# The second LayerNorm of a decoder layer: mean from row sums of the down weights, squares on ScalarE, z in two PSUM banks

## The chip, the cores and the metric

The kernel runs on the 8 cores of one Trainium2 chip. A core has TensorE (matmuls; PE), VectorE (DVE), ScalarE (ACT), GpSimd (POOL) and SyncE (SP, which here issues all DMAs). The metric is the device time in microseconds (us) of the slowest core. Matmul results go to PSUM, eight banks of 512 fp32 columns in 128 partitions; everything else lies in SBUF.

## What is computed

One decoder layer over 256 positions of width 1024, all in fp32. The part that matters here is the MLP and what follows it:

```python
D_MODEL, D_FF = 1024, 4096
def layer_norm(x, g, b):
    mu = jnp.mean(x, axis=-1, keepdims=True)
    var = jnp.mean(jnp.square(x - mu), axis=-1, keepdims=True)
    return (x - mu) * lax.rsqrt(var + LN_EPS) * g + b
...
x = layer_norm(DEEPNORM_ALPHA * x + mix, ln1_g, ln1_b)       # first LayerNorm
h = jnp.square(jax.nn.relu(x @ w_up + b_up))                 # (256, 4096)
h = h @ w_down + b_down                                      # (256, 1024)
x = layer_norm(DEEPNORM_ALPHA * x + h, ln2_g, ln2_b)         # second LayerNorm
```

`mix` is the output projection of attention and a gated linear recurrence; neither is touched.

## The kernel before

Each core computes the attention keys and values and the recurrence for the positions it needs, and then 32 positions of its own (`OWN`) through the output projection, both LayerNorms and the MLP. All weights are streamed from HBM in 46 chunks of 1 MB, (128, 2048) fp32, through a ring of 17 slots (`ring`, `slot(n)`, semaphores `slot_in`). SyncE issues them in order; a chunk waits for the one 17 places ahead of it in the ring to be used (`used`). Chunks 14 to 29 are `w_up`, chunks 30 to 45 `w_down`. The down chunks go into slots that the up projection frees; nothing is loaded over them.

The order on every engine is the order in which the code is written; engines wait for one another by semaphores. Rows are laid out so that all 128 partitions work: for 32 positions, partition group `g` (of `G` = 4, 32 partitions each) holds columns `g * 256` to `(g + 1) * 256` of the 1024. So a row of the down projection is spread over four groups of `QW` = 256 columns, and a mean over 1024 columns needs a sum along 256 columns and one over the four groups. The latter is a matmul with `mean_w`, a 128 x 128 matrix with 1/1024 where row and column belong to the same position.

The down projection runs over `f` = 0 to 31, blocks of 128 of the 4096 hidden channels, two to a chunk. `down(f)` issues four matmuls, one for each group, whose stationary operand is `h_t` (128 x 32) and whose moving operand is 256 columns of the chunk; all accumulate in `bank[1]`. An fp32 matmul is two passes, so two records of the profile. The last chunk (f = 30, 31) is loaded in four pieces: f = 30 whole (`last_in[0]`), and f = 31 in column ranges of 128, 64 and 64 per group (`LAST`, `last_in[1]` to `[3]`), each with matmuls of its own. Ahead of f = 0, `start_from_residual` puts the residual (less its own mean, `res2`) into `bank[1]`, so that after f = 31 the bank holds z, whose mean is then that of the down projection alone.

After some f (`WARM`: 23 to 27 and 29) `keep_busy` issues 3 or 6 transposes (L437) whose result nobody reads.

After the last matmul (L417) of f = 31 the end runs on VectorE, with a small matmul between: `bn_stats` over 256 columns (L680), `bn_aggr` (L682), mean to mean square (L684), matmul with `quarter_w` over the four groups (L458, `bank[2]`), a copy (L687), the negative variance (L689), then (z - mean) * gain (L691) beside the square root on ScalarE (L534), the reciprocal (L694) and the last step with the bias (L697), which writes `y`. SyncE sends `y` out (L204).

The first LayerNorm (L641 to L660) takes another way: the sum comes from an accumulator of VectorE (L641), the squares from one of ScalarE (L525), and one-column matmuls with `mean_w` (L379, L381, L383) sum over the groups.

## Time and profile before

| | us |
|---|---|
| time of the kernel, median of 2 runs (163.1 to 163.57) | 163.34 |
| own time of the profiled execution | 164.82 |
| its span (core 0, the slowest; 159.0 to 163.0 over the cores) | 163.0 |
| TensorE matmul busy | 124.1 (76%) |
| VectorE busy | 32.2 (20%) |
| ScalarE busy | 29.6 (18%) |
| moved by DMA | 49.87 MB, 306 GB/s |

The span goes from the first to the last instruction of a core; the execution's own time has 1.8 us more around it. PEclk is the TensorE clock that the throttle granted: 0.5 is 1.2 GHz, the lower of two levels; the upper (2.4 GHz) shows as 1.0, or as 0.81 on cores 0 and 1 of this execution. An "x8" is eight records; four matmuls of four column groups run beside one another.

### The profile page before, as it was taken

What the parts mean: (1) busy time and instruction counts of PE and PEld (TensorE: products, weight loads), DVE (VectorE), ACT (ScalarE), POOL (GpSimd) and SP (SyncE); (2) the same over time, 40 slices, a digit from 0 to 9 for tenths busy, and PEclk for the clock granted to TensorE, in tenths of its full rate; (3) what the DMA queues carried; (4) which work ended last, traced back from release to release, by engine and by line L of the source; (5) the groups of instructions that cost most, each with busy time, mean ns of one, the idle gap of its engine ahead of it and who ended that gap; (6) DMA issues with size and microseconds to landing.
All of it is one profiled execution on the core that took longest, in us unless ns stands there. A gap on an engine that the chain in (4) does not pass through costs nothing.

```text
span 163.0 us, 2081 instructions; the slowest of 8 cores (159.0 to 163.0 us)
## 1 busy us (share of the span) xinstructions
PE 124.1 (76%) x897; PEld 65.4 (40%) x897; DVE 32.2 (20%) x89; ACT 29.6 (18%) x56; POOL 6.1 (4%) x22
## 2 busy tenths in 40 slices
PE   0039999999999899999399993469657644768971
PEld 0027868378888444475222210023212111213440
DVE  0006049910031396020600300040000000000023
ACT  3000020510799707080200010000100000000000
POOL 7000600000000000000000000000000000000000
PEclk9999999959999999999858887555755555555685
DMA  5999999999999999999999999999999999999500
GB/s 147 275 315 307 312 350 326 336 348 314 342 362 330 328 306 352 336 328 338 342 324 328 350 328 340 334 344 336 320 330 352 326 352 340 322 338 273 176 7 32
DMA packets 7649, 49.87 MB, mean 306 GB/s; under 512 B 980, under 2 KB 1364, under 8 KB 1748
## 3 DMA queue, kind: packets, MB, share of 16 engines
q1 hardware_dynamic: 7640, 49.74, 92.5%
q8 instruction: 7, 0.11, 0.4%
q14 instruction: 2, 0.02, 0.1%
HBM read 49.60 MB, written 0.13 MB: 305 GB/s over the span
## 4 chain that ended last, share of the span: by engine, by line
PE 48%; DMA 45%; SPq 3%; DVE 2%; issue 1%; ACT 0%
DMA ring<-w_dn_dram 22%; PE bank L259 20%; DMA ring<-w_up_dram 18%; PE bank L325 9%; DMA xt<-xt_dram 6%; PE bank L417 4%; PE bank L252 3%; SPq L200 3%; PE bank L305 2%; PE bank L437 2%; PE bank L372 2%; PE bank L292 2%; PE bank L394 1%; PE bank L359 1%; PE bank L339 1%
## 5 line engine op out<-in xcount | busy, mean ns | idle before, releaser
L259 PE MATMUL bank<-xt,ring 128*128 128x256 f32 x128 | 32.9, 421 | 10.9 <-DMA xt<-xt_dram 10.9
L417 PE MATMUL bank<-ring,decay 128*32 128x256 f32 (+2 forms) x272 | 28.8, 567 | 13.2 <-DMA ring<-w_dn_dram 13.1
L259 PEld LDWEIGHTS bank<-xt,ring 128*128 128x128 f32 x128 | 27.0, 213 | 16.9 <-DMA xt<-xt_dram 10.9
L394 PE MATMUL bank<-ring,root 128*32 128x512 f32 x128 | 20.4, 782 | 5.6 <-DMA ring<-w_up_dram 5.0
L417 PEld LDWEIGHTS bank<-ring,decay 128*32 128x32 f32 x272 | 9.5, 148 | 29.5 <-DMA ring<-w_dn_dram 19.7
L325 PE MATMUL bank<-ring,xt 128*128 128x512 f32 x32 | 14.2, 595 | 0.0
L394 PEld LDWEIGHTS bank<-ring,root 128*32 128x32 f32 x128 | 4.0, 130 | 19.7 <-DMA ring<-w_up_dram 10.1
L680 DVE BATCH_NORM_STATS2 part_stats<-bank 128x6 f32<-128x256 f32 x1 | 0.4, 433 | 48.2 <-PE bank L417 48.2
L325 PEld LDWEIGHTS bank<-ring,xt 128*128 128x128 f32 x32 | 5.9, 191 | 7.1 <-issue 7.1
L534 ACT ACTIVATE dev<-neg_var,eps 128x1 f32<-128x1 f32 x1 | 0.3, 295 | 43.9 <-DVE neg_var L689 43.9
L532 ACT COPY decay<-bank 128x512 f32<-128x512 f32 x2 | 1.2, 585 | 33.2 <-PE bank L401 33.2
L668 DVE TENSOR_TENSOR gate_r<-bank,spread 128x512 f32<-128x512 f32 x2 | 1.4, 692 | 25.4 <-PE bank L394 25.4
L581 DVE SCALAR_TENSOR_TENSOR xc<-xrp,par,xc 128x256 f32<-128x256 f32 x12 | 5.8, 485 | 0.4
L437 PE MATMUL bank<-ident 128*128 128x128 f32 x21 | 5.0, 370 | 0.0
L252 PE MATMUL bank<-ring,spread_w 4*128 4x512 f32 x10 | 4.8, 608 | 0.0
L437 PEld LDWEIGHTS bank<-ident 128*128 128x128 f32 x21 | 2.9, 178 | 4.2 <-issue 4.2
L475 ACT COPY xrp<-bank 128x256 f32<-128x256 f32 x4 | 1.5, 373 | 14.1 <-PE bank L259 14.1
L305 PE MATMUL bank<-ring,xt 128*32 128x128 f32 x128 | 3.9, 274 | 0.0
L597 DVE TENSOR_TENSOR gate_i<-gate_i,xc 128x1024 f32<-128x1024 f32 x1 | 1.2, 1226 | 13.4 <-ACT gate_i L490 13.4
L305 PEld LDWEIGHTS bank<-ring,xt 128*32 128x32 f32 x128 | 3.4, 110 | 1.1 <-issue 1.1
L372 PE MATMUL bank<-ring,cat 128*32 128x256 f32 x64 | 3.7, 380 | 0.0
L292 PE MATMUL bank<-xc,gate_w 128*128 128x256 f32 x16 | 3.6, 379 | 0.0
(129 smaller groups left out, 81.7 us busy)
## 6 DMA issues: line engine op xcount, KB each, us to landing
ring<-w_up_dram SPq DMA_DIRECT2D x16, 1024.0 KB, 27.7
ring<-w_dn_dram SPq DMA_DIRECT2D x15, 1024.0 KB, 34.8
ring<-w_in_dram SPq DMA_DIRECT2D x10, 1024.0 KB, 21.5
ring<-w_out_dram SPq DMA_DIRECT2D x4, 1024.0 KB, 35.1
xt<-xt_dram SPq DMA_DIRECT2D x1, 1024.0 KB, 9.6
ring<-w_dn_dram SPq DMA_DIRECT2D x1, 512.0 KB, 31.0
prob<-gates_dram SPq DMA_DIRECT2D x1, 256.0 KB, 12.8
ring<-w_dn_dram SPq DMA_DIRECT2D x1, 256.0 KB, 29.2
```

Source lines behind the costliest of these rows:

```text
L200: sy.dma_start(slot(n), src).then_inc(slot_in[n % RING], 16)
L252: pe.matmul(bank[2 + n][:, :], spread_w[:, :], rows[:, 512 * n:512 * (n + 1)], start=True, stop=True).then_inc(spread_ok, 1)
L259: i = pe.matmul(dst, w[:, j % 2, k, :], xt[:, k, :], start=k == 0, stop=k == KT - 1)
L292: i = pe.matmul(bank[(0, 1, 6, 7)[j]][:, n * SEQ:(n + 1) * SEQ], gate_w[:, n, j, :], xc[:, j * SEQ:(j + 1) * SEQ], start=True, stop=True)
L305: i = pe.matmul(dst[g * OWN:(g + 1) * OWN, 0:P], xt[:, k, FIRST_OWN:], w[:, k % 4, g * P:(g + 1) * P], start=k == 0, stop=k == KT - 1)
L325: i = pe.matmul(bank[4 + s][:, :], xt[:, k, s * P:(s + 1) * P], w[:, k % 4, :], start=k == 0, stop=k == KT - 1)
L339: i = pe.matmul(bank[2 + n][g * OWN:(g + 1) * OWN, 0:SEQ], qt[:, h, :], kt[:, h // 2, :], start=True, stop=True)
L372: i = pe.matmul(bank[3][g * OWN:(g + 1) * OWN, 0:QW], cat[:, k, :], w[:, n % 2, g * QW:(g + 1) * QW], start=n == 0, stop=n == KT - 1)
L394: i = pe.matmul(bank[4 + u][g * OWN:(g + 1) * OWN, :], x1_t[:, k % 2, (k // 2) * OWN:(k // 2 + 1) * OWN], w[:, g, :], start=k == 0, stop=k ...
L417: i = pe.matmul(bank[1][g * OWN:(g + 1) * OWN, a:c], h_t[:, u, b, g0 * OWN:(g0 + 1) * OWN], w[:, G * a + g * (c - a):G * a + (g + 1) * (c ...
L437: pe.transpose(bank[7][:, 0:P], ident[:, :], ident[:, :])
L581: V.scalar_tensor_tensor(dst, xrp[:, j, t:t + SEQ], par[:, c:c + 1], bias_t[:, j, :] if t == 0 else dst, ALU.mult, ALU.add).then_inc(conv_ ...
```

## The change

z is kept in two banks: columns 0 to 127 of each group in `bank[1]`, 128 to 255 in `bank[0]` (`HZ` = 128), and `down(f)` issues eight matmuls of 128 columns instead of four of 256. The mean no longer comes from z. VectorE sums each row of the down weights over all 1024 columns and divides by 1024 (`sum_weights`, a `tensor_scalar` with `accum_out`, its product written to `w_scaled`, which nobody reads), once per f and for f = 31 in the three pieces of `LAST`, where each piece starts from the sum before it. TensorE multiplies `h_t` with this column (`add_mean`, four matmuls of one column per f, into `bank[4]`), one f behind `down`. When z is complete, ScalarE squares each half from its bank with an accumulator (`z_sq`), two one-column matmuls with `mean_w` add the halves and groups in `bank[2]`, in which epsilon already lies from a matmul ahead of f = 0, and the square root takes the negative square of the mean (`neg_sq`) as its bias. The normalising product is done in two halves. `quarter_w`, `bn_stats`, `bn_aggr` and the copy are gone.

```diff
--- before.py
+++ after.py
@@ -37,6 +37,7 @@
 JT = LRU_W // P
 QW = D // G
 UB = FF // (G * 512)
+HZ = QW // 2
 LAST = [(0, QW // 2), (QW // 2, QW * 3 // 4), (QW * 3 // 4, QW)]
 CHUNK = 2048
 RING = 17
@@ -103,13 +104,15 @@
         z, scaled = (kt[:, 2 * n:2 * n + 2, :] for n in range(2))
         row_sum, neg_local, mean, off, off_sq, sq_sum, dev, r_dev = (
             sb(n, [P, 2]) for n in ("row_sum", "neg_local", "mean", "off", "off_sq", "sq_sum", "dev", "r_dev"))
-        base_sum, base_mean, neg_var = (sb(n, [P, 1]) for n in ("base_sum", "base_mean", "neg_var"))
-        part_stats, quarter, quarter_w = sb("part_stats", [P, 6]), sb("quarter", [P, 2]), sb("quarter_w", [P, P])
-        whole = sb("whole", [P, 2])
+        base_sum, base_mean = (sb(n, [P, 1]) for n in ("base_sum", "base_mean"))
+        w_sums = sb("w_sums", [P, FF // P + len(LAST) - 1])
+        z_sq, neg_sq, eps_part = sb("z_sq", [P, 2]), sb("neg_sq", [P, 1]), sb("eps_part", [P, 1])
         eps, warm = sb("eps", [P, 1]), sb("warm", [P, 1])
 
         x1, res2, squares, x1_t = (root[:, n * QW:(n + 1) * QW] for n in range(4))
         x1_t = x1_t.rearrange("p (b c) -> p b c", b=2)
+
+        w_scaled = xc
 
         h_in, h_rows = (t[:, :].rearrange("p (u c) -> p u c", u=UB) for t in (gate_r, gate_i))
         h_t = decay[:, :].rearrange("p (u b c) -> p u b c", u=UB, b=4)
@@ -142,11 +145,9 @@
         dev_ok, r_dev_ok, scaled_ok, ln_ok = sem("dev_ok"), sem("r_dev_ok"), sem("scaled_ok"), sem("ln_ok")
         x1t_ok, x1t_out, res2_ok = sem("x1t_ok"), sem("x1t_out"), sem("res2_ok")
         base_ok, base_out, res2_c_ok = sem("base_ok"), sem("base_out"), sem("res2_c_ok")
-        down_ok, part_ok, quarter_ok, moment_ok, quarter_w_ok = (
-            sem("down_ok"), sem("part_ok"), sem("quarter_ok"), sem("moment_ok"), sem("quarter_w_ok"))
-        whole_ok = sem("whole_ok")
-        y_mean_ok, neg_var_ok, y_scaled_ok, y_dev_ok, y_r_ok, y_ok = (
-            sem("y_mean_ok"), sem("neg_var_ok"), sem("y_scaled_ok"), sem("y_dev_ok"), sem("y_r_ok"), sem("y_ok"))
+        z_ok, w_sum_ok, z_sq_ok = (sem("z_ok0"), sem("z_ok1")), sem("w_sum_ok"), sem("z_sq_ok")
+        z_mean_ok, z_sq_mean_ok, neg_sq_ok = sem("z_mean_ok"), sem("z_sq_mean_ok"), sem("neg_sq_ok")
+        y_scaled_ok, y_dev_ok, y_r_ok, y_ok = sem("y_scaled_ok"), sem("y_dev_ok"), sem("y_r_ok"), sem("y_ok")
         h_in_ok, h_ok, ht_ok, ht_out = sem("h_in_ok"), sem("h_ok"), sem("ht_ok"), sem("ht_out")
 
 
@@ -219,6 +220,7 @@
             GP.memset(xrp[:, :, 0:TAPS - 1], 0.0).then_inc(zeros_ok, 1)
             GP.memset(qt[:, :, :], 0.0).then_inc(zeros_ok, 1)
             GP.memset(eps[:, :], LN_EPS).then_inc(zeros_ok, 1)
+            GP.memset(eps_part[:, :], LN_EPS * D / G).then_inc(zeros_ok, 1)
             GP.memset(ident[:, :], 0.0).then_inc(ident_ok, 1)
             pool.wait_ge(ident_ok, 1)
             GP.affine_select(out=ident[:, :], in_=ident[:, :], compare_op=ALU.not_equal, fill=1.0, base=0,
@@ -241,8 +243,6 @@
                 pool.wait_ge(mean_w_ok, n + 1)
                 GP.affine_select(out=mean_w[:, :], in_=mean_w[:, :], compare_op=ALU.not_equal, fill=1.0 / D,
                                  base=-OWN * n, pattern=[[0, G], [-1, OWN]], channel_multiplier=1).then_inc(mean_w_ok, 1)
-            pool.wait_ge(mean_w_ok, G + 1)
-            GP.tensor_scalar(quarter_w[:, :], mean_w[:, :], float(QW), None, ALU.mult).then_inc(quarter_w_ok, 1)
 
 
         @block.tensor
@@ -410,17 +410,35 @@
                     pe.wait_ge(*arrived(n))
                 w = slot(n)[:, (f % 2) * D:(f % 2 + 1) * D]
                 u, g0, b = f // 16, f // 4 % 4, f % 4
-                for m, (a, c) in enumerate(LAST if last else [(0, QW)]):
-                    if m > 0:
+                for m, (a, c) in enumerate(LAST if last else [(0, HZ), (HZ, QW)]):
+                    if last and m > 0:
                         pe.wait_ge(last_in[1 + m], 16)
+                    half = a // HZ
                     for g in range(G):
-                        i = pe.matmul(bank[1][g * OWN:(g + 1) * OWN, a:c], h_t[:, u, b, g0 * OWN:(g0 + 1) * OWN],
-                                      w[:, G * a + g * (c - a):G * a + (g + 1) * (c - a)], start=False,
-                                      stop=last and c == QW)
+                        first = G * a + g * (c - a) if last else g * QW + a
+                        i = pe.matmul(bank[1 - half][g * OWN:(g + 1) * OWN, a - half * HZ:c - half * HZ],
+                                      h_t[:, u, b, g0 * OWN:(g0 + 1) * OWN], w[:, first:first + c - a], start=False,
+                                      stop=last and c in (HZ, QW))
+                    if last and c in (HZ, QW):
+                        i.then_inc(z_ok[half], 1)
+                    if last and m == 0:
+                        add_mean(f - 1)
+                if f % 2 == 1 and not last:
+                    i.then_inc(down_used, 1)
+                if f > 0 and not last:
+                    add_mean(f - 1)
+
+            def add_mean(f):
+
+                last = f == FF // P - 1
+                sums = f + len(LAST) - 1 if last else f
+                u, g0, b = f // 16, f // 4 % 4, f % 4
+                pe.wait_ge(w_sum_ok, sums + 1)
+                for g in range(G):
+                    i = pe.matmul(bank[4][g * OWN:(g + 1) * OWN, 0:1], h_t[:, u, b, g0 * OWN:(g0 + 1) * OWN],
+                                  w_sums[:, sums:sums + 1], start=f == 0, stop=last)
                 if last:
-                    i.then_inc(down_ok, 1)
-                elif f % 2 == 1:
-                    i.then_inc(down_used, 1)
+                    i.then_inc(z_mean_ok, 1)
 
             def start_from_residual():
 
@@ -429,7 +447,9 @@
                 pe.wait_ge(res2_c_ok, 1)
                 for g in range(G):
                     r = slice(g * OWN, (g + 1) * OWN)
-                    pe.matmul(bank[1][r, 0:QW], ident[:, r], res2[:, :], start=True, stop=False)
+                    for half in range(2):
+                        pe.matmul(bank[1 - half][r, 0:HZ], ident[:, r], res2[:, half * HZ:(half + 1) * HZ], start=True,
+                                  stop=False)
 
             def keep_busy(times):
 
@@ -443,8 +463,9 @@
                 up(1, k)
                 if k == 2:
                     turn_h(0)
-            pe.wait_ge(quarter_w_ok, 1)
             start_from_residual()
+            pe.wait_ge(zeros_ok, 4)
+            pe.matmul(bank[2][:, 0:1], mean_w[:, :], eps_part[:, :], start=True, stop=False)
             pe.wait_ge(ht_out, 1)
             for f in range(FF // P):
                 if f == 4:
@@ -454,8 +475,11 @@
                 down(f)
                 keep_busy(WARM.get(f, 0))
 
-            pe.wait_ge(moment_ok, 1)
-            pe.matmul(bank[2][:, 0:2], quarter_w[:, :], quarter[:, :], start=True, stop=True).then_inc(y_mean_ok, 1)
+            add_mean(FF // P - 1)
+            for half in range(2):
+                pe.wait_ge(z_sq_ok, half + 1)
+                i = pe.matmul(bank[2][:, 0:1], mean_w[:, :], z_sq[:, half:half + 1], start=False, stop=half == 1)
+            i.then_inc(z_sq_mean_ok, 1)
 
 
         @block.scalar
@@ -530,8 +554,13 @@
             for u in range(UB):
                 act.wait_ge(ht_ok, u + 1)
                 nc.scalar.copy(h_t[:, u, :, :], bank[6 + u][:, :].rearrange("p (b c) -> p b c", b=4)).then_inc(ht_out, 1)
-            act.wait_ge(neg_var_ok, 1)
-            A(dev[:, 1:2], neg_var[:, :], ACT.Sqrt, bias=eps[:, :], scale=-1.0).then_inc(y_dev_ok, 1)
+            for half in range(2):
+                act.wait_ge(z_ok[half], 1)
+                A(squares[:, half * HZ:(half + 1) * HZ], bank[1 - half][:, 0:HZ], ACT.Square,
+                  accum_out=z_sq[:, half:half + 1]).then_inc(z_sq_ok, 1)
+            act.wait_ge(z_sq_mean_ok, 1)
+            act.wait_ge(neg_sq_ok, 1)
+            A(dev[:, 1:2], bank[2][:, 0:1], ACT.Sqrt, bias=neg_sq[:, :]).then_inc(y_dev_ok, 1)
 
 
         @block.vector
@@ -676,24 +705,37 @@
             V.tensor_scalar(res2[:, :], res2[:, :], base_mean[:, :], None, ALU.subtract).then_inc(res2_c_ok, 1)
 
 
-            dve.wait_ge(down_ok, 1)
-            V.bn_stats(part_stats[:, :], bank[1][:, 0:QW]).then_inc(part_ok, 1)
-            dve.wait_ge(part_ok, 1)
-            V.bn_aggr(quarter[:, :], part_stats[:, :]).then_inc(quarter_ok, 1)
-            dve.wait_ge(quarter_ok, 1)
-            V.scalar_tensor_tensor(quarter[:, 1:2], quarter[:, 0:1], quarter[:, 0:1], quarter[:, 1:2], ALU.mult,
-                                   ALU.add).then_inc(moment_ok, 1)
-            dve.wait_ge(y_mean_ok, 1)
-            V.tensor_copy(whole[:, :], bank[2][:, 0:2]).then_inc(whole_ok, 1)
-            dve.wait_ge(whole_ok, 1)
-            V.scalar_tensor_tensor(neg_var[:, :], whole[:, 0:1], whole[:, 0:1], whole[:, 1:2], ALU.mult,
-                                   ALU.subtract).then_inc(neg_var_ok, 1)
-            V.scalar_tensor_tensor(scaled[:, 1, :], bank[1][:, 0:QW], whole[:, 0:1], spread[:, R_G2:R_G2 + QW],
-                                   ALU.subtract, ALU.mult).then_inc(y_scaled_ok, 1)
+            def sum_weights(f, first, end, n, before):
+
+                if n > 0:
+                    dve.wait_ge(w_sum_ok, n)
+                V.tensor_scalar(w_scaled[:, 0:end - first], slot(DN0 + f // 2)[:, first:end], 1.0 / D, before, ALU.mult,
+                                ALU.add, accum_out=w_sums[:, n:n + 1]).then_inc(w_sum_ok, 1)
+
+            for f in range(FF // P - 1):
+                if f == FF // P - 2:
+                    dve.wait_ge(last_in[0], 16)
+                elif f % 2 == 0:
+                    dve.wait_ge(*arrived(DN0 + f // 2))
+                sum_weights(f, f % 2 * D, (f % 2 + 1) * D, f, 0.0)
+            for m, (a, c) in enumerate(LAST):
+                n = FF // P - 1 + m
+                dve.wait_ge(last_in[1 + m], 16)
+                sum_weights(FF // P - 1, D + G * a, D + G * c, n, w_sums[:, n - 1:n] if m > 0 else 0.0)
+
+            dve.wait_ge(z_mean_ok, 1)
+            V.tensor_scalar(neg_sq[:, :], bank[4][:, 0:1], bank[4][:, 0:1], -1.0, ALU.mult,
+                            ALU.mult).then_inc(neg_sq_ok, 1)
+            for half in range(2):
+                c = slice(half * HZ, (half + 1) * HZ)
+                dve.wait_ge(z_sq_ok, half + 1)
+                V.scalar_tensor_tensor(scaled[:, 1, c], bank[1 - half][:, 0:HZ], bank[4][:, 0:1],
+                                       spread[:, R_G2 + half * HZ:R_G2 + (half + 1) * HZ], ALU.subtract,
+                                       ALU.mult).then_inc(y_scaled_ok, 1)
             dve.wait_ge(y_dev_ok, 1)
             V.reciprocal(r_dev[:, 1:2], dev[:, 1:2]).then_inc(y_r_ok, 1)
             dve.wait_ge(y_r_ok, 1)
-            dve.wait_ge(y_scaled_ok, 1)
+            dve.wait_ge(y_scaled_ok, 2)
             V.scalar_tensor_tensor(y[:, :], scaled[:, 1, :], r_dev[:, 1:2], spread[:, R_B2:R_B2 + QW], ALU.mult,
                                    ALU.add).then_inc(y_ok, 1)
```

On TensorE, the end of the down projection, from the transposes ahead of f = 30 to the first matmul behind f = 31 (`ring` is a down chunk, `decay` holds `h_t`). Before:

```order
L437 MATMUL bank<-ident 128x128 x3
L417 MATMUL bank<-ring,decay 32x256 [waits last_in0]
L417 MATMUL bank<-ring,decay 32x256 x3
L417 MATMUL bank<-ring,decay 32x128 [waits last_in1]
L417 MATMUL bank<-ring,decay 32x128 x3
L417 MATMUL bank<-ring,decay 32x64 [waits last_in2]
L417 MATMUL bank<-ring,decay 32x64 x3
L417 MATMUL bank<-ring,decay 32x64 [waits last_in3]
L417 MATMUL bank<-ring,decay 32x64 x3
L458 MATMUL bank<-quarter,quarter_w 128x2 [waits moment_ok]
```

and now, from f = 30 to the last piece of f = 31:

```order
L419 MATMUL bank<-ring,decay 32x128 [waits last_in0]
L419 MATMUL bank<-ring,decay 32x128 x7
L438 MATMUL bank<-w_sums,decay 32x1 [waits w_sum_ok]
L438 MATMUL bank<-w_sums,decay 32x1 x3
L419 MATMUL bank<-ring,decay 32x128 [waits last_in1]
L419 MATMUL bank<-ring,decay 32x128 x3
L438 MATMUL bank<-w_sums,decay 32x1 [waits w_sum_ok]
L438 MATMUL bank<-w_sums,decay 32x1 x3
L419 MATMUL bank<-ring,decay 32x64 [waits last_in2]
L419 MATMUL bank<-ring,decay 32x64 x3
L419 MATMUL bank<-ring,decay 32x64 [waits last_in3]
L419 MATMUL bank<-ring,decay 32x64 x3
```

Behind each group of down matmuls stands one of the mean for the f before, which waits for VectorE's sum; the last two pieces of f = 31 stand behind that of f = 30.

On VectorE, from the last step of the residual to the end of the program. Before:

```order
L676 TENSOR_SCALAR root<-root,base_mean 128x256 [waits base_out]
L680 BN_STATS part_stats<-bank 128x6 [waits down_ok]
L682 BN_AGGR quarter<-part_stats 128x2 [waits part_ok]
L684 SCALAR_TENSOR_TENSOR quarter<-quarter 128x1 [waits quarter_ok]
L687 COPY whole<-bank 128x2 [waits y_mean_ok]
L689 SCALAR_TENSOR_TENSOR neg_var<-whole 128x1 [waits whole_ok]
L691 SCALAR_TENSOR_TENSOR kt<-bank,whole,spread 128x256
L694 RECIPROCAL r_dev<-dev 128x1 [waits y_dev_ok]
L697 SCALAR_TENSOR_TENSOR y<-kt,r_dev,spread 128x256 [waits y_scaled_ok,y_r_ok]
```

and now the last rows, from the sum of f = 29 on (28 more sums and the one of f = 28 stand ahead of them, behind the same step of the residual):

```order
L712 TENSOR_SCALAR xc,w_sums<-ring 128x1024 [waits w_sum_ok]
L712 TENSOR_SCALAR xc,w_sums<-ring 128x1024 [waits w_sum_ok,last_in0]
L712 TENSOR_SCALAR xc,w_sums<-ring 128x512 [waits w_sum_ok,last_in1]
L712 TENSOR_SCALAR xc,w_sums<-ring,w_sums 128x256 [waits w_sum_ok,last_in2]
L712 TENSOR_SCALAR xc,w_sums<-ring,w_sums 128x256 [waits w_sum_ok,last_in3]
L727 TENSOR_SCALAR neg_sq<-bank 128x1 [waits z_mean_ok]
L732 SCALAR_TENSOR_TENSOR kt<-bank,spread 128x128 [waits z_sq_ok] x2
L736 RECIPROCAL r_dev<-dev 128x1 [waits y_dev_ok]
L739 SCALAR_TENSOR_TENSOR y<-kt,r_dev,spread 128x256 [waits y_scaled_ok,y_r_ok]
```

The statistics behind the last matmul have gone, and the sums stand in VectorE's queue ahead of the negative square and the normalising.

## Rows read from the trace of the kernel before

**Rows 1.** the page: TensorE clock in 40 slices of 4.08 us; chain by engine

```profile
PEclk9999999959999999999858887555755555555685
...
PE 48%; DMA 45%; SPq 3%; DVE 2%; issue 1%; ACT 0%
```

**Rows 2.** cores: span and mean granted clock, the slowest

```profile
core 0: 163.0 us, clock 0.787
```

**Rows 3.** the chain in order of time, core 0: start us, us, what

```profile
148.07 1.08 PE bank L417 x8
...
155.00 1.19 PE bank L417 x16
...
156.74 1.24 PE bank L417 x32
...
158.00 0.44 DVE part_stats L680
...
160.40 0.48 DVE y L697
```

**Rows 4.** stretches of 1 us, core 0: busy by engine; last clock, DMA share, GB/s

```profile
151.00:152.00 1.00, 1.00 (x7) 0.63 (x11) 0.00 (x0) 0.00 (x0) 0.00 (x0) 0.50 0.74 253
152.00:153.00 1.00, 1.00 (x10) 0.23 (x3) 0.00 (x0) 0.00 (x0) 0.00 (x0) 0.59 0.67 252
```

**Rows 5.** issues of the chunk with f = 28, 29 (L200) and of the last four pieces (L198)

```profile
L200 SPq DMA_DIRECT2D ring<-w_dn_dram x1: 7692/7692/7692, 116.3 to 116.3; - x1
...
DMA to landing us min/median/max: 37.5/37.5/37.5
...
L198 SPq DMA_DIRECT2D ring<-w_dn_dram x4: 2450/2828/2947, 124.0 to 132.3; - x4
...
DMA to landing us min/median/max: 24.1/27.9/31.0
```

**Rows 6.** TensorE in order of time, two chunks of the steady part, core 0

```profile
128.32 1.94 PE L417 MATMUL bank<-ring,decay 128*32 128x256 f32 x16 [1.19 <-DMA ring<-w_dn_dram]
131.82 1.94 PE L417 MATMUL bank<-ring,decay 128*32 128x256 f32 x16 [1.56 <-DMA ring<-w_dn_dram]
```

**Rows 7.** one-column matmuls of the first LayerNorm in order of time

```profile
78.92 0.43 PE L381 MATMUL bank<-sq_sum,mean_w 128*128 128x1 f32 x2 [0.40 <-ACT root L525]
...
79.21 0.41 PE L383 MATMUL bank<-off_sq,mean_w 128*128 128x1 f32 x2
```

**Rows 8.** VectorE by form, then the accumulating instruction in order of time

```profile
L599 DVE SCALAR_TENSOR_TENSOR root<-gate_r,root 128x1024 f32<-128x1024 f32 x1 | 1.2, 1224 | 4.7 <-ACT gate_r L502 4.7
...
L601 DVE TENSOR_SCALAR root<-root 128x1024 f32<-128x1024 f32 x1 | 0.7, 693 | 0.0
...
77.55 0.42 DVE L641 SCALAR_TENSOR_TENSOR kt<-xq,bank 128x256 f32<-128x256 f32 x1 [3.41 <-PE bank L372]
77.89 0.08 DVE L641 DVE_READ_ACCUMULATOR kt<-xq,bank 128x1 f32 x1
...
78.08 0.15 DVE L645 TENSOR_SCALAR neg_local<-row_sum 128x1 f32<-128x1 f32 x1
```

**Rows 9.** the first LayerNorm's chain in order of time, core 0

```profile
78.27 0.51 ACT L525 ACTIVATE root<-kt,neg_local 128x256 f32<-128x256 f32 x1 [4.71 <-DVE neg_local L645]
...
78.69 0.19 ACT L525 ACTIVATION_READ_ACCUMULATOR root<-kt,neg_local 128x1 f32 x1
...
79.66 0.26 ACT L527 ACTIVATE dev<-bank,eps 128x1 f32<-128x1 f32 x1 [0.79 <-PE bank L383]
80.02 0.16 DVE L658 RECIPROCAL r_dev<-dev 128x1 f32<-128x1 f32 x1 [0.45 <-ACT dev L527]
80.22 0.48 DVE L660 SCALAR_TENSOR_TENSOR root<-kt,r_dev,spread 128x256 f32<-128x256 f32 x1
```

**Rows 10.** ScalarE by form, 128 columns from PSUM

```profile
L506 ACT ACTIVATE q_rows<-bank 128x128 f32<-128x128 f32 x1 | 0.3, 278 | 0.6 <-PE bank L305 0.6
```

## The prediction

> **What bounds the kernel now.** I read the page first. The chain that ended last is split between TensorE (PE) and the transfers [rows 1]: most of the 163.0 us goes into fetching weights, and the change moves no byte. So the question is confined to the end of the program. The chain in order of time says who is late there [rows 3]. On core 0, the slowest [rows 2], the last wait for a down chunk ends at 148.07 (f = 24). From there to the last down matmul PE is never idle: it ends at 156.74 + 1.24 = 157.98. Then follow one after another the statistics on VectorE (DVE), a small matmul, and the normalisation; `y` is there at 160.40 + 0.48 = 160.88. The output transfer and the end take the other 2.1 us of the span.
>
> The landings say how far behind the data PE is. The chunk with f = 28 and 29 is issued at 116.3 and lands 37.5 us later, at 153.8; the four pieces of the last chunk are issued from 124.0 to 132.3 and land from 155.0 (124.0 + 31.0) to 156.4 (132.3 + 24.1) [rows 5]. PE starts f = 28 at 155.00 and f = 30 at 156.74: in core 0's tail it is bound by its own work, one or two microseconds behind the data. Its clock is part of that: granted 0.50 (1.2 GHz) in 151 to 152, and it rises to the upper level only within 152 to 153 [rows 4]; the page shows 0.8 for the next slice [rows 1]. A row of f takes 1.08 us before that and 1.19 / 2 = 0.60 after it.
>
> **Part 1, the end behind the last matmul.** Before: 157.98 to 160.88, so 2.9 us. After, ScalarE (ACT) squares the second half (the first half is squared under the last matmuls), PE adds it, ACT takes the root, DVE the reciprocal and the last step. The first LayerNorm has just that sequence [rows 9]: PE begins 0.65 after the ACT operation starts (78.27 to 78.92) with 256 columns. With 128 columns from PSUM the same kind of operation takes 0.28 [rows 10] in place of 0.51, the accumulator read 0.19 [rows 9]; I take 0.50 from the last matmul to the small one. That one takes 0.43 [rows 7], the root 0.26, then 0.10 of gap (79.92 to 80.02), 0.16, 0.04 and the last step 0.48 [rows 9], with gaps of 0.04 ahead of root and matmul: 2.05 us. This part gains 0.87 us, if the mean is there in time. The new normalising in two halves lies on DVE between the square and the root, each half some 0.35 (0.48 less 128 columns at 1.05 ns, below), under 0.5 + 0.26 + 0.1 of other work; nothing is left of it on the path.
>
> **Part 2, what PE gets in its tail.** Splitting 256 columns into two banks doubles the records, not the columns. The last two f make 32 records in 1.24 us, the two before them 16 in 1.19 [rows 3]: 16 extra records cost 0.05, and 8 per f some 0.03. I take nothing.
> The row of the mean is another matter: per f four more matmuls of one column, each two passes with weights of its own, and hardly a column under which the loading could hide. The trace of before has no such group. Its nearest rows are the one-column matmuls of the first LayerNorm: L381 and L383 start 0.29 apart for two passes [rows 7], with as many weight columns (128) as the four groups here together, at the upper clock [rows 1]. The lower end is the 0.03 of covered records. I take 0.22 at the upper clock, near that row, since one of the two loads can go under the matmul ahead, and 0.35 at 0.50 (times 0.81 / 0.5). Between chunks there is room for it: in the steady part PE works 1.94 us for a chunk and idles 1.2 to 1.6 [rows 6], and two such groups take 0.7. In the tail there is none. Eight of them stand between 148.07 and the last down matmul: three under the low clock, 3 x 0.35 = 1.05, which pushes as much work behind the rise of the clock, where it takes 1.05 x 0.62 = 0.65; five at 0.22 = 1.10. Together 1.75, between 0.25 (all at the lower end) and 2.3 (at 0.29). The last down matmul ends at 157.98 + 1.75 = 159.7, and `y` at 159.7 + 2.05 = 161.8, against 160.88: **0.9 slower**, with 160.3 and 162.4 as its ends.
>
> **Part 3, the sums on DVE.** Each f costs a pass of DVE over 1024 weight columns with an accumulator, in order, each behind a wait for the one ahead. Of the price the trace gives two bounds: 0.69 for the plain TENSOR_SCALAR of 1024 columns (L601), 1.22 for a form of the same size with two inputs (L599) [rows 8]. The one form with an accumulator, L641, took 0.42 for 256 columns, which is on the line of L599 ((1.22 - 0.42) / 768 = 1.05 ns a column), though it has two inputs as well. From its start to the next instruction's start are 0.53 [rows 8], so the accumulator read and the wait add 0.11. I take 1.33 per f, as an accumulator is what L641 and the sum share; the lower bound is 0.80. By the Trainium skill (VectorE: DVE Perf Modes, "The perf-mode tier table") an fp32 tensor_scalar from SBUF does two elements a cycle and a reduction only one; L601 and L641 agree with the two halves of that, and the sum is both at once. By the first half of the rule it would be 0.80 here, by the second 1.33.
> At 1.33 DVE keeps pace with the chunks in the steady part (2.7 us of the 3.3 that a chunk takes: from 128.32 [rows 6] to 148.07 [rows 3] there are six), but not with the end, where data for 2 f lands at 153.8 and all the rest by 156.4 [rows 5]. Three full sums (3 x 1.33), one of 512 columns (0.42 + 256 x 0.00105 + 0.11 = 0.80) and two of 256 (2 x 0.53) end at 153.8 + 5.86 = 159.7. Behind them stand the last mean matmul with its hops (0.45), the negative square (0.2), the two halves of the normalising (0.7), the reciprocal (0.2) and the last step (0.5): 161.75. So DVE comes to the **same end as PE**; each alone gives 0.9 slower. At 0.80 a sum this path is 2 us shorter and hidden.
> In PE's queue the last two pieces (`bank[0]`) stand behind the mean of f = 30, whose sum is ready at 153.8 + 4.0 = 157.8: no later than PE gets there, at no cost.
>
> **The rest** costs nothing. The fifth residual step splits like the others; the epsilon's matmul comes at 110, where PE then has 2 us in hand; the memset on GpSimd is one of many some 100 us ahead of its use; SyncE's queue is the same, since no chunk is loaded over a down chunk, so DVE's late reading holds no transfer back.
>
> **The sum.** 161.8 for 160.88 on core 0. The run takes the latest of eight cores and the later of two paths, so I add nothing for luck: +0.9 on a span of 163.0 and an own time of 164.8, that is about 165.7 for a profiled execution, and on the median of 163.34: **164.3 us**, between 163.0 and 165.3 by the ends of parts 2 and 3 (a little of the mean's upper end, and one core's landing later than another's).
>
> **Rivals.**
> *The sums are cheap and PE's rows nearly so.* Then the shorter end shows. At 0.80 a sum DVE is hidden; at the lower price PE ends at 158.2 and `y` at 160.3: -0.6. If moreover the busier PE gets the upper clock earlier, PE waits for the last landing at 156.4 instead, needs 0.3 for the last piece and 2.05 behind it: 158.8, so -2.1, and 161.2 us. For it: PE works 1.94 of some 3.3 us now [rows 6], and would work 2.6. Against it: the row of the accumulator, and that both must hold. 161.2 to 162.9, chance 0.18.
> *The clock does not rise in the tail* (the one that ends slower). On core 0 it rises behind a stretch in which PE was busy throughout [rows 4]. The mean groups put up to 0.35 of every 2 us into that stretch in which hardly a column passes, and from 156 on PE may wait for DVE. If the rise fails, the 5.3 us from 152.7 to 157.98 take 8.0 to 8.5 at 0.50, and eight groups 2.8: the last matmul ends near 163.7, `y` near 165.8, 4.9 late: 168.2. It decides from the point where the rise comes 2 us or more later than now: each microsecond of delay costs some 0.6. Chance 0.12.
> *DVE falls behind all along.* From 1.65 us a sum (half of the 3.3 per chunk) the sums of 32 f, begun at 110, end later whatever the landings; at 1.8 they end near 110 + 31 x 1.8 + 1.3 = 167, 7 late. Against it: no row of this kind is longer than 1.22. Chance 0.04.
> **Chances.** Likeliest case 0.66, of which most lies in 163.4 to 165.3. Under 2% (3.3 us) this kernel's measurement hardly tells a change from none. Faster by over 2% (below 160.1) needs more than the best case above: 0.03. Slower by over 2% (above 166.6) are the clock rival and the slow DVE: 0.15. Within: 0.82. For 8 in 10 the range leaves out those and the lowest tip of the first rival: 161.7 to 166.7.
>
> **What would show it.** In the profile of the changed kernel: (1) the sums' rows, 1.2 and an accumulator read of 0.08 against 0.7; (2) L438: how far apart the down matmuls around it start, 0.2 at the upper clock; (3) from the last L419 to `y` 2.05 us; (4) in the chain both L438 and the sum stand near the end, and if the sum waits last, the small matmul follows directly on it; (5) PEclk rising near 152 as before. I am wrong if the 128-column square with its read takes much over 0.5, if the mean's matmuls hide, or if the clock changes its time.

## The result and the profile after

The changed kernel is slower: 166.36 us against 163.43 (medians of 11 and 10 runs), ratio 1.018 (95% interval 1.015 to 1.021). Measured once more on another chip (experiment e11) it is 1.012 (1.008 to 1.016). So the change costs 1.2 to 1.8%, some 2 to 3 us, where 0.9 was forecast. 166.36 lies inside the range of 161.7 to 166.7, near its upper end, and above the 163.4 to 165.3 in which most of the likeliest case was to lie. The profiled execution has a span of 164.4 us on core 0 and an own time of 166.2.

The page of the changed kernel: VectorE's busy share and TensorE's clock in 40 slices, the chain by engine, and the groups of the down projection (columns: busy, mean ns, idle before).

```profile
DVE  0006049910021496021500300078688687756983
...
PEclk9999999959999999999757888655865555555586
...
DMA 46%; PE 41%; DVE 7%; SPq 3%; issue 1%; ACT 0%; DVEq 0%
...
L712 DVE TENSOR_SCALAR_CACHE_REDUCE xc<-ring 128x1024 f32<-128x1024 f32 (+1 forms) x32 | 38.5, 1203 | 10.8 <-DMA ring<-w_dn_dram 9.7
...
L419 PE MATMUL bank<-ring,decay 128*32 128x128 f32 (+1 forms) x520 | 29.8, 387 | 13.1 <-DMA ring<-w_dn_dram 13.1
...
L438 PEld LDWEIGHTS bank<-w_sums,decay 128*32 128x32 f32 x256 | 11.3, 159 | 1.3 <-DVE xc L712 0.6
```

TensorE's clock has much the pattern that it had [rows 1], but on this core the rise at the end comes at 155.7 instead of 152.7. VectorE is at 6 to 9 tenths for most of the down stage, and its share of the chain is 7% instead of 2% [rows 1]. The form of 1024 columns apart from the others:

```profile
L712 DVE TENSOR_SCALAR_CACHE_REDUCE xc<-ring 128x1024 f32<-128x1024 f32 x31 | 37.8, 1220 | 10.7 <-DMA ring<-w_dn_dram 9.7
```

A full sum takes 1.22 us, the upper of the two bounds [rows 8], under an operation name of its own (CACHE_REDUCE).

The chain that ended last on core 0 (start us, us, what) answers to [rows 3]:

```profile
149.12 1.24 DVE xc L712 x2
...
151.74 1.24 DVE xc L712 x2
...
154.35 1.24 DVE xc L712 x2
...
159.73 0.50 DVE xc L712 x2
...
160.27 0.25 PE bank L438 x8
160.52 0.64 PE bank L481 x4
...
161.68 0.48 DVE y L739
```

Where TensorE's matmuls stood in the chain before, VectorE's sums stand, one behind the other, from 149.12 to 160.23: f = 24 starts at 149.12, f = 26 at 151.74, f = 28 at 154.35. Then come the last group of the mean (L438), the matmuls of the squares behind it in TensorE's queue (L481), the root, reciprocal and `y` at 161.68 + 0.48 = 162.16. The issues of the last four pieces and their landings, against [rows 5]:

```profile
L199 SPq DMA_DIRECT2D ring<-w_dn_dram x4: 2547/2808/5351, 121.5 to 132.6; - x4
...
DMA to landing us min/median/max: 23.8/28.9/33.6
```

The last piece lands at 132.6 + 23.8 = 156.4, as before (156.4). `y` came 4.5 us after that before, and comes 5.7 after it now (the landing is at 156.45 unrounded).

On this core TensorE is hardly ahead of VectorE:

```profile
159.59 0.45 PE L419 MATMUL bank<-ring,decay 128*32 128x64 f32 x16
...
160.29 0.20 ACT L559 ACTIVATION_READ_ACCUMULATOR root<-bank 128x1 f32 x1
```

z is complete at 160.04 and its second square at 160.49, beside the last sum at 160.23. So core 0 of this execution alone would not show which of the two engines costs the time. On the seven other cores z is complete 1.3 to 1.5 us ahead of the last sum, and there VectorE alone ends the program.

Core 3 of the same execution shows a second thing, TensorE in order of time at the end:

```profile
159.76 0.24 PE L438 MATMUL bank<-w_sums,decay 128*32 128x1 f32 x8 [1.54 <-DVE xc L712]
...
159.94 1.01 PE L481 MATMUL bank<-z_sq,mean_w 128*128 128x1 f32 x4
```

The four one-column records of L481 take 1.01 us there, against some 0.7 on core 0. TensorE had waited 1.5 us for the sum, and its granted clock, upper until 160.0 on this core, has fallen to 0.5. On five of the eight cores the clock had fallen by then, and `y` comes 2.2 to 2.3 us behind the last sum; on the other three it had not, and `y` comes 1.9 behind it. So a late sum can make what follows it slower too; in e11 it did so on no core (1.9 on all eight).

### The profile page after: what moved, and what is told of

Read it like the earlier page. It is cut to its first block, busy times and chain, and to the rows that moved or that the text cites. A ratio compares the mean times of both kernels' runs of the same rounds, so it can differ in the third digit from the quotient of the medians.

```text
span 164.4 us, 3200 instructions; the slowest of 8 cores (161.2 to 164.4 us)
## 1 busy us (share of the span) xinstructions
PE 126.4 (77%) x1413; PEld 84.6 (51%) x1413; DVE 71.0 (43%) x154; ACT 30.3 (18%) x60; POOL 5.6 (3%) x22
## 4 chain that ended last, share of the span: by engine, by line
DMA 46%; PE 41%; DVE 7%; SPq 3%; issue 1%; ACT 0%; DVEq 0%
DMA ring<-w_dn_dram 22%; PE bank L259 19%; DMA ring<-w_up_dram 17%; PE bank L325 8%; DMA xt<-xt_dram 7%; DVE xc L712 6%; SPq L201 3%; PE bank L252 3%; PE bank L305 2%; PE bank L292 2%; PE bank L372 2%; PE bank L394 1%; PE bank L359 1%; PE bank L339 1%; PE bank L481 0%
## 5 line engine op out<-in xcount | busy, mean ns | idle before, releaser
L712 DVE TENSOR_SCALAR_CACHE_REDUCE xc<-ring 128x1024 f32<-128x1024 f32 (+1 forms) x32 | 38.5, 1203 | 10.8 <-DMA ring<-w_dn_dram 9.7
L259 PE MATMUL bank<-xt,ring 128*128 128x256 f32 x128 | 32.0, 413 | 12.1 <-DMA xt<-xt_dram 12.1
L419 PE MATMUL bank<-ring,decay 128*32 128x128 f32 (+1 forms) x520 | 29.8, 387 | 13.1 <-DMA ring<-w_dn_dram 13.1
L419 PEld LDWEIGHTS bank<-ring,decay 128*32 128x32 f32 x520 | 18.4, 152 | 16.6 <-DMA ring<-w_dn_dram 13.2
L438 PEld LDWEIGHTS bank<-w_sums,decay 128*32 128x32 f32 x256 | 11.3, 159 | 1.3 <-DVE xc L712 0.6
L438 PE MATMUL bank<-w_sums,decay 128*32 128x1 f32 x256 | 8.6, 193 | 0.2 <-DVE xc L712 0.2
L559 ACT ACTIVATE root<-bank 128x128 f32<-128x128 f32 x2 | 0.6, 278 | 43.5 <-PE bank L419 43.5
```

Source lines behind the costliest of these rows:

```text
L259: i = pe.matmul(dst, w[:, j % 2, k, :], xt[:, k, :], start=k == 0, stop=k == KT - 1)
L419: i = pe.matmul(bank[1 - half][g * OWN:(g + 1) * OWN, a - half * HZ:c - half * HZ], h_t[:, u, b, g0 * OWN:(g0 + 1) * OWN], w[:, first:firs ...
L438: i = pe.matmul(bank[4][g * OWN:(g + 1) * OWN, 0:1], h_t[:, u, b, g0 * OWN:(g0 + 1) * OWN], w_sums[:, sums:sums + 1], start=f == 0, stop=last)
L712: V.tensor_scalar(w_scaled[:, 0:end - first], slot(DN0 + f // 2)[:, first:end], 1.0 / D, before, ALU.mult, ALU.add, accum_out=w_sums[:, n: ...
```

## The experiments

All were compared with the kernel before on their own chip. The last column is the time from the landing of the last weight piece to `y`, the mean over the eight cores of the profiled execution, from each core's landings; it frees the comparison from when the data came.

The recorded expectations name three explanations by letter. A: VectorE's full sums end the program late. B: TensorE's one-column matmuls of the mean are what costs. C: the change slows the transfers themselves, as VectorE reads the ring.

| kernel | ratio to before (95%) | last landing to y, us |
|---|---|---|
| before (first profile) | | 3.8 |
| e1 before again | 0.998 (0.995 to 1.002) | 3.6 |
| the changed kernel | 1.018 (1.015 to 1.021) | 5.2 |
| e11 the changed kernel again | 1.012 (1.008 to 1.016) | 4.4 |
| e2 short sums | 0.999 (0.996 to 1.003) | 2.5 |
| e3 no mean rows | 1.010 (1.004 to 1.017) | 5.2 |
| e12 no mean rows again | 1.010 (1.006 to 1.015) | 5.2 |
| e4 sums on two engines | 1.001 (0.997 to 1.005) | 3.3 |
| e5 short sums from f = 28 | 1.001 (0.997 to 1.004) | 2.9 |
| e7 the new end alone | 0.996 (0.993 to 0.999) | 2.3 |
| e6 sums of z | 0.997 (0.994 to 1.000) | 3.1 |
| e10 sums of z again | 0.998 (0.995 to 1.000) | 2.9 |
| e8 sums of z, one bank | 0.999 (0.996 to 1.001) | 3.3 |
| e9 sums of z, three banks | 1.005 (1.003 to 1.007) | 3.5 |

**e1, the kernel before again** (no edit).

> The kernel before once more, against itself: 163.4 us, ratio 1.00. My theory (A) says that its first profiled execution (span 163.0, own time 164.8 against a median of 163.4) was one in which TensorE came late at the end of core 0: there y was ready 4.5 us behind the last landing, while on cores 2, 5 and 7 it was 3.3. In this profile the slowest core should show y 3.3 to 4.0 us behind its last landing. Rival (C), that all executions of before look like the first and the change slows the transfers themselves, expects 4.5 again.

Measured: ratio 0.998; own profile span 162.2 on core 1, the slowest, against 163.0. Its chain:

```profile
118.72 35.53 DMA ring<-w_dn_dram
...
156.83 0.36 PE bank L417 x8
...
157.22 0.44 DVE part_stats L680
...
159.57 0.48 DVE y L697
```

and the landings of its last pieces:

```profile
L198 SPq DMA_DIRECT2D ring<-w_dn_dram x4: 2578/2818/4202, 123.4 to 133.1; - x4
...
DMA to landing us min/median/max: 23.7/27.9/32.1
```

The last piece lands at 133.1 + 23.7 = 156.8; the last eight records (L417 x8) start there, and `y` is ready at 160.05, 3.3 us after it. Here TensorE had waited for data until 154.25 and was at its upper clock; in the first profile it came from behind on core 0 and lost 1.2 us more. So the 4.5 of that profile is not what every execution has on its slowest core, as A had it and C had not. It is not rare on a single core either: in this same profile cores 2 and 4, which are not the slowest, have 4.2 and 4.6 us, and the mean over the eight cores differs little (3.6 against 3.8).

**e2, short sums.**

```diff
             def sum_weights(f, first, end, n, before):
 
+                if True:
+                    end = first + 64
                 if n > 0:
```

> The changed kernel, but each sum on VectorE takes only the first 64 columns of its piece (the mean is then not the row's mean); waits, matmuls of the mean and the end are as in the changed kernel. Theory A (VectorE's full sums, some 1.3 us each, end the program late): the sums, now about 0.3 us, are hidden, and the end is that of TensorE or of the last landing plus 2.1 us: 162.5 to 164.3 us, ratio 0.995 to 1.005. Rival B (the one-column matmuls in TensorE's tail are what costs): nearly the time of the changed kernel, 165.5 to 166.5, ratio 1.012 to 1.02.

Measured: 0.999.

```profile
L714 DVE TENSOR_SCALAR_CACHE_REDUCE xc<-ring 128x64 f32<-128x64 f32 x32 | 7.0, 220 | 39.1 <-DMA ring<-w_dn_dram 38.6
```

With 0.22 us a sum instead of 1.22 the whole loss is gone. Rival B, TensorE's rows of the mean, falls; they are all still there.

**e3 and e12, no rows of the mean.**

```diff
             def add_mean(f):
 
                 last = f == FF // P - 1
+                if not last:
+                    return
...
-                                  w_sums[:, sums:sums + 1], start=f == 0, stop=last)
+                                  w_sums[:, sums:sums + 1], start=True, stop=last)
```

> The changed kernel with full sums on VectorE, but TensorE multiplies only the last of them (31 of the 32 groups of one-column matmuls and their waits are left out, so the mean is that of f = 31 alone). Theory A: no change against the changed kernel, 165.8 to 166.6, ratio 1.015 to 1.02, as the last sum still comes at the same time. Rival B: the time of the tail's eight groups comes back, 163 to 164.5, ratio below 1.007.

> The changed kernel with 31 of the 32 groups of the mean's matmuls left out once more (the mean is that of f = 31 alone), on the same chip. Equal to the changed kernel within 0.3%: 1.011 to 1.017. If the rows cost something of their own besides the late sums, it is 0.4% or more below it.

Measured: 1.010 both times; on one chip with it the changed kernel had 1.012 (e11, below). Taking 31 of 32 groups from TensorE gives nothing back that can be told. The ratio itself missed both bands expected for e3 (1.015 to 1.020 under A, below 1.007 under B), and its interval (1.004 to 1.017) reaches into both; e12 lies just under its 1.011 to 1.017. The case against B rests on e2, on e11 beside e12, and on the trace. In order of time on the slowest core of e3:

```profile
157.45 0.32 PE L419 MATMUL bank<-ring,decay 128*32 128x64 f32 x8 [0.16 <-DMA ring<-w_dn_dram]
157.83 0.28 ACT L561 ACTIVATE root<-bank 128x128 f32<-128x128 f32 x1 [0.32 <-PE bank L419]
...
160.09 0.48 DVE L714 TENSOR_SCALAR_CACHE_REDUCE xc<-ring,w_sums 128x256 f32<-128x256 f32 x1
...
160.63 0.24 PE L440 MATMUL bank<-w_sums,decay 128*32 128x1 f32 x8 [2.87 <-DVE xc L714]
...
160.81 1.01 PE L483 MATMUL bank<-z_sq,mean_w 128*128 128x1 f32 x4
```

TensorE has finished z at 157.77 and ScalarE squares the second half at 157.83. Then TensorE waits 2.87 us for VectorE's last sum, which starts at 160.09. L483 again takes 1.01 us after that wait. Over the eight cores z is complete 0.4 us behind the last landing, against 1.8 in the changed kernel, and `y` comes 5.2 behind it in both: TensorE's end moved by 1.4 us and `y` did not. The fallen clock does not come with every such wait: on cores 5 to 7 it fell and `y` is 2.3 us behind the last sum, on cores 0 to 4, which waited 2.3 to 3.0 us as well, it had not and `y` is 1.85 behind it.

**e11, the changed kernel again** (no edit).

> The changed kernel once more, everything computed. The first measurement gave 1.018, the run without the mean's rows 1.010 on another chip, with the same 5.2 us from the last landing to y in both profiles. If VectorE's sums are the whole cost, this and the next run on one chip agree: both between 1.011 and 1.017.

Measured: 1.012, within what was expected; e12 on the same chip 1.010, a little under it. The first 1.018 lies above both. The 0.6% between the two measurements of one kernel is not explained by anything tried here.

The two profiles of this kernel show what the cost hangs on, though. Where the last piece lands 2.4 to 2.8 us behind the chunk with f = 28 and 29 (six cores of the first profile, two of e11), `y` comes 5.1 to 5.9 us behind that last landing. Where the gap is 3.2 to 4.6 us (the other two, and the other six), VectorE has caught up in part, and `y` comes 3.2 to 4.6 us behind it. This does not explain the ratios: e12 has short gaps on most cores, 5.2 us in the last column, and 1.010.

**e4, sums on two engines.** Odd f from 7 on, and the first piece of f = 31, go to ScalarE:

```diff
+            for n in on_act:
...
+                A(gate_r[:, 0:piece.shape[1]], piece, ACT.Copy, scale=1.0 / D,
+                  accum_out=w_sums[:, n:n + 1]).then_inc(w_act_ok, 1)
```

> The changed kernel with the sums of odd f from 7 on, and the first piece of f = 31, on ScalarE (a copy with scale and accumulator, about 1.1 + 0.2 us each), the others on VectorE; everything is computed. Theory A: the last sum is ready some 2 us earlier, 0.9 to 1.3 us behind the last landing, and the time falls by 2 to 2.5 us to 163.6 to 164.5, ratio 1.001 to 1.007, about where TensorE's own tail ends. Rival B: no gain, 166.0 to 166.6. Rival C (reading the ring slows the transfers): no gain either, as as much is read.

Measured: 1.001. ScalarE and VectorE in order of time (rows of the sums, and the first square):

```profile
153.94 1.06 ACT L574 ACTIVATE gate_r<-ring 128x1024 f32<-128x1024 f32 x1 [1.87 <-DMA ring<-w_dn_dram]
153.94 1.22 DVE L735 TENSOR_SCALAR_CACHE_REDUCE xc<-ring 128x1024 f32<-128x1024 f32 x1 [1.79 <-DMA ring<-w_dn_dram]
...
155.87 0.63 ACT L574 ACTIVATE gate_r<-ring 128x512 f32<-128x512 f32 x1 [0.78 <-DMA ring<-w_dn_dram]
...
157.35 0.48 DVE L735 TENSOR_SCALAR_CACHE_REDUCE xc<-ring,w_sums 128x256 f32<-128x256 f32 x1
...
157.86 0.28 ACT L578 ACTIVATE root<-bank 128x128 f32<-128x128 f32 x1 [1.27 <-PE bank L427]
```

Both engines start on the chunk at 153.94, as it lands, and on core 0 of the changed kernel it landed at 153.90; the last sum starts at 157.35 instead of 159.73, under TensorE's last matmuls. As much of the ring is read as in the changed kernel, and the loss is gone: rival C falls for a cost of this size. Some tenths of a us from the reading would not show in these intervals.

**e5, short sums from f = 28 on.**

```diff
+                if f >= 28:
+                    end = first + 64
```

> The changed kernel with full sums for f = 0 to 27 and sums over only 64 columns from f = 28 on (six sums; the mean is not the row's mean). Theory A says only the backlog behind the landing of f = 28 counts: as fast as with all sums short, ratio 0.997 to 1.004 (163 to 164.3 us on this chip). If the full sums also cost in the steady part (through TensorE's waits or the transfers), it stays at 1.007 or more.

Measured: 1.001 (0.997 to 1.004). 28 full sums are still made, and cost nothing that the interval can tell; what costs is the six behind the landing of f = 28, as the prediction's part 3 had it.

**e7, the new end alone** (the edits of e2 and e3 together).

> The changed kernel with sums over 64 columns only and 31 of the 32 groups of the mean's matmuls left out (the mean is that of a part of f = 31): what is left of the change is the split into two banks and the new end behind the last matmul. My sum says that the end alone gains 0.87 us: ratio 0.995 (0.993 to 0.998). If the end gains nothing, 1.00, equal to the run with short sums and all rows of the mean (0.999); then the rows of the mean cost nothing either. If it does gain, the difference to that run is the price of the mean's rows in TensorE's tail: expected 0.8 us, for which my prediction had put 1.75.

Measured: 0.996. The slowest core in order of time, from the last group of the mean (L440), which directly follows the last down matmuls, to `y`:

```profile
155.44 0.23 PE L440 MATMUL bank<-w_sums,decay 128*32 128x1 f32 x8
155.74 0.27 ACT L561 ACTIVATE root<-bank 128x128 f32<-128x128 f32 x1
...
155.89 0.64 PE L483 MATMUL bank<-z_sq,mean_w 128*128 128x1 f32 x4 [0.21 <-ACT root L561]
...
156.57 0.26 ACT L565 ACTIVATE dev<-bank,neg_sq 128x1 f32<-128x1 f32 x1 [0.47 <-PE bank L483]
...
157.06 0.48 DVE L743 SCALAR_TENSOR_TENSOR y<-kt,r_dev,spread 128x256 f32<-128x256 f32 x1
```

The last down matmul ends at 155.63 by its record, `y` is ready at 157.54: 1.9 us on every core, forecast 2.05, before 2.9. The end gives its 1.0 us, of which 0.65 shows in the time (0.4% of 162.1). Against e2 (0.999, on another chip) the rows of the mean cost 0.3%, 0.5 us, though the two intervals overlap, so this alone does not show a cost.

**e6 and e10, sums of z instead of sums of the weights.**

```diff
+            for half in range(2):
+                dve.wait_ge(z_ok[half], 1)
+                V.tensor_scalar(w_scaled[:, half * HZ:(half + 1) * HZ], bank[1 - half][:, 0:HZ], 1.0, 0.0, ALU.mult,
+                                ALU.add, accum_out=w_sums[:, half:half + 1]).then_inc(w_sum_ok, 1)
...
-                act.wait_ge(z_ok[half], 1)
+                act.wait_ge(w_sum_ok, half + 1)
```

> A version of my own, everything computed: z in two banks and squares on ScalarE as in the changed kernel, but no row sums of the weights: VectorE sums each half of z from its bank (with an accumulator, 128 columns, about 0.29 + 0.11 us) before ScalarE squares it (the two may not read one bank at a time), and two one-column matmuls give the mean. Behind the last matmul: 0.4 + 0.5 + 0.43 + 0.26 + 0.1 + 0.16 + 0.5 with gaps 2.45 us instead of 2.9: 0.4 to 0.5 us faster than before, ratio 0.997 (0.994 to 1.000). Rival: the halves' normalising on VectorE comes behind ScalarE's square and takes the gain back, 1.000 or more.

> The two-bank version that sums z itself once more, everything computed, to narrow its interval: ratio 0.997 (0.995 to 0.999).

Measured: 0.997 and 0.998, each with an interval that ends at 1.000. Both point to 0.3%, some 0.4 us. It is the best version here that computes everything, but neither run alone tells it from no change. Chain of e6 on its slowest core:

```profile
148.10 1.01 PE bank L419 x16
149.11 0.83 PE bank L441 x3
...
154.96 0.84 PE bank L419 x24
...
155.82 0.31 DVE xc L697 x2
...
156.17 0.62 PE bank L464 x4
...
157.75 0.48 DVE y L712
```

By the records the last down matmul ends 2.27 us ahead of `y` on every core (2.40 in e10), forecast 2.45. The first two rows serve below: down matmuls (1.01) and transposes (0.83) at the lower clock, in two banks and without rows of the mean.

**e8, the same with one bank.**

> The version that sums z itself, but z in one bank of 256 columns as before the change, one sum on VectorE and one square on ScalarE behind it. Everything is computed. Behind the last matmul: sum 0.5, square and its read 0.6, then as in the two-bank version: 2.7 us against 2.44 there and 2.91 before. Ratio 0.998 (0.996 to 1.001). Rival: the split gives nothing (2.44 here too), as both halves are complete at nearly the same time.

Edit: `Z_PARTS = [(0, QW)]`, one sum and one square of 256 columns. Measured 0.999; 2.50 us from the last matmul to `y` on every core, where 2.7 was expected. On the same chip and at the same granted clock (0.81) the version with two banks needs 2.40 (e10), so the split is worth 0.10 us, below what the times can tell. (The 2.27 of e6 was at 1.0.)

**e9, the same with three banks.**

> The same with z in three banks of 128, 64 and 64 columns, so that only 64 columns are left to sum and square after the last piece. Everything is computed. Three sums on VectorE in a row instead of two: if the first are done under the last matmuls, 2.3 us behind the last matmul, ratio 0.996; if all three parts are complete at nearly the same time, three instructions in a row cost more than two, 2.6 us or more, ratio 0.998.

Edit: `Z_PARTS` of 128, 64 and 64 columns in `bank[1]`, `bank[0]` and `bank[3]`. Measured 1.005 (1.003 to 1.007): slower than either line expected, with 2.7 to 2.9 us behind the last matmul. The end of its chain:

```profile
156.49 0.96 PE bank L466 x6
157.45 0.81 PE bank L470 x6
...
158.78 0.48 DVE y L711
```

All three parts are complete within 0.3 us of one another, so little hides; and each part brings two more one-column records to each of the two sums over the groups. In the chain L466 and L470 take 0.96 and 0.81 us, where in e10, on the same chip and at the same clock, the two sums of four records take 0.75 and 0.55. I had counted VectorE's instructions and not TensorE's. Behind the last matmul this makes 0.5 us (2.9 against 2.4); by the ratios e9 is 1.2 us slower than e10, and the other 0.7 is not explained. Each f takes twelve matmuls there instead of eight, which was not tried apart.

## Why the prediction was right, and where it was not

The direction and the mechanism of part 3 were right, the size was too small: 0.9 us forecast, 2 to 3 measured. That the result still lies in the range is in part luck: the upper end was there for a clock that does not rise and for slow sums, not for what came.

**Part 1 (the end, 2.05 us) held**: 1.9 in e7. In the changed kernel itself the path behind the late sum is another: I had put the two halves of the normalising there, and it is L481, which stands behind L438 in TensorE's queue (0.64 us on core 0, 1.01 on core 3). On core 3 both squares had been read out at 158.67, more than a us before L481 starts (159.94); on core 0 the second was read out only at 160.49, as L481 starts. From the end of the last sum (160.23) to `y` (162.16) it is 1.9 us on core 0, forecast 2.05, and 0.3 more where the clock has fallen. Whether L481 ahead of the last L438 would save something on cores like core 3 was not tried.

**Part 2 (the rows of the mean, 1.75 us) was mis-sized.** TensorE in order of time, the changed kernel, at the lower clock and at the upper:

```profile
151.05 1.08 PE L419 MATMUL bank<-ring,decay 128*32 128x128 f32 x16
...
152.95 0.63 PEld L419 LDWEIGHTS bank<-ring,decay 128*32 128x32 f32 x16 [0.33 <-issue]
...
156.79 0.74 PE L419 MATMUL bank<-ring,decay 128*32 128x128 f32 x16
...
157.20 0.28 PEld L438 LDWEIGHTS bank<-w_sums,decay 128*32 128x32 f32 x8
...
157.41 0.72 PE L419 MATMUL bank<-ring,decay 128*32 128x128 f32 x16
...
158.09 0.62 PE L457 MATMUL bank<-ident 128*128 128x128 f32 x3
```

At the lower clock a round of down matmuls, mean and three transposes takes 1.90 us (151.05 to 152.95); without rows of the mean it is 1.01 + 0.83 = 1.84 (e6, at 148.10). So a group costs 0.06, where I had taken 0.35. At the upper clock f = 28 and f = 29 with a group each take 1.30 (156.79 to 158.09), against the 1.19 of [rows 3]: 0.05 a group, where I had taken 0.22. The eight loads of a group, 159 ns each on the mean, take 0.28 us together, so they run side by side, and they start while the down matmuls still run; the lower end of my range (0.03 a group) was the near one, the row of the first LayerNorm, where nothing stands beside the loads, the wrong neighbour. By this the rows of the mean cost some 0.4 us in the tail. The mean's matmuls hiding was one of my signs of being wrong, and for this part it came. Part 2 alone, with 0.4 in place of 1.75, would have given a kernel some 0.5 us faster. That the forecast stayed at 0.9 slower is luck: part 3 had come out at the same end.

**Part 3 (the sums) held in its mechanism and size.** Forecast 1.33 a sum and 5.86 us from the start of f = 28 to the end of the last; measured 1.26 to 1.35 from one start to the next, and 160.23 - 154.35 = 5.88. The start came 0.45 later than the chunk's landing (153.9): chunk 43 had landed 2.3 us behind chunk 42, less than the 2.6 that VectorE needs for one, a backlog that I had put at nothing. I had also called it free that the last two pieces wait for the mean of f = 30. On cores 1 to 4 and 6 TensorE waited 0.2 to 0.9 us for that sum when the last piece had already landed. That did not lengthen the program, since the last sum comes later still. e2, e4 and e5 take the late sums away in three ways and each time the loss is gone; e3 and e12 take the rival away and the loss stays.

**What failed is the comparison**, as far as the profiles can tell. I set VectorE's end against `y` at 160.88 of the one profiled execution, on a core where TensorE itself was late by 1.2 us. VectorE's end hangs on the landings alone, so it does not share that lateness: where TensorE waits for data, the kernel before ends 3.3 us behind the last landing (e1, its slowest core), and the changed kernel 5.1 to 5.9 where the last landings come close behind one another. I had the landings in view [rows 5], and the own time of the profile lay 1.5 us above the median; I took that as an offset of both kernels, and it was lateness of the path which the change replaces. With 3.3 in place of 4.5 and the backlog of 0.45 the same sum gives 0.9 + 1.2 + 0.4 = 2.5 us, within the 2 to 3 measured. This is worked out afterwards, from the slowest core of one profile each, and no run tests it. The means over all eight cores rise by less, 1.4 to 1.6 us (0.6 to 0.8 by e11), so how the 2 to 3 us come together over the cores stays open.

Of the rivals, the clock's came in part. On core 0 the rise came at 155.7 instead of 152.7, past the 2 us of delay from which I had let this rival decide, and TensorE's end on that core is late with it (160.04). It is no effect that shows elsewhere: the median of the rise over the eight cores is 149.9, against 151.8 before. And the clock fell back before the end on five cores. The cheap sums did not exist: 1024 columns took 1.22 us with the accumulator, against 0.69 without it [rows 8]. By the Trainium skill (VectorE: DVE Perf Modes, "The perf-mode tier table") an fp32 `tensor_scalar` from SBUF goes at two elements a cycle and `tensor_reduce` at one; the sum, though written as a `tensor_scalar`, went at the pace of the latter.

## What to carry to other kernels

Work moved off the end onto an idle engine is only free if that engine can take the last transfers as fast as they land: count what it still has to do behind the last landing, not its share over the stage (here 1.3 us a sum against 1.6 available looked safe, and six sums stood behind the landing of the last chunk but one). Put the new path against the old one from a point that both share, such as the last landing, and over all cores, not against one core's end. Splitting a reduction to hide its parts pays only if the parts are complete apart in time, and each part brings its own small matmuls.

## What the runs showed of the hardware

- VectorE's `tensor_scalar` with an accumulator takes 1.22 us for 1024 fp32 columns from SBUF (0.69 without one [rows 8]), 0.22 for 64, plus 0.08 for the accumulator read.
- ScalarE's copy with an accumulator takes 1.06 us for the same 1024 columns and 0.19 for the read (e4): 1.25 us against VectorE's 1.30, so the same work is no dearer there.
- Four one-column matmuls in four column groups of TensorE, between other matmuls, cost some 0.06 us at 1.2 GHz and 0.05 at the upper clock; with 128-column weights and nothing beside them, a pair of passes takes 0.29 us from its start to the next pair's [rows 7].
- At the end of the changed kernel TensorE waited some 1.5 us for the sum, and on five of eight cores its clock had fallen to 1.2 GHz when the last four records ran; they took 1.01 us instead of some 0.7 (core 3 against core 0). After waits of 2.3 to 3.0 us in e3 it had fallen on three cores and not on five.
